# A hybrid decoder step: three dense projections fed with the unnormalised residual, scaled where they leave PSUM

**Profiler page.** How to read it: one execution, slowest core, us unless ns; L and a number is a source line. 1 busy time by engine, 2 the same in 40 slices (tenths; PEclk the granted TensorE clock), 3 DMA queues, 4 the chain that set the end, 5 groups by cost and what they waited for, 6 DMA issues and landing times.

```text
span 1873.5 us, 27167 instructions
## 1 busy us (share of the span) xinstructions
PE 1743.0 (93%) x9882; PEld 1461.6 (78%) x9882; DVE 1288.8 (69%) x1413; ACT 988.3 (53%) x943; POOL 144.8 (8%) x226
## 2 busy tenths in 40 slices
PE   5999988899998987888999999999999999999993
PEld 4788886899998654377888888888888888888882
DVE  5874574555544434233988988889888898898982
ACT  3552240344432223113777777777777777777760
POOL 1340000000001343201000000000000000000000
PEclk8999898999999997896999999999999999999996
DMA  7313124355545999943999999999999999999962
GB/s 277 134 38 150 47 101 152 146 184 184 182 157 206 345 386 390 396 193 137 371 365 383 385 366 398 375 370 385 373 389 370 368 392 377 385 368 370 393 253 59
DMA packets 92749, 529.27 MB, mean 283 GB/s; under 512 B 11305, under 2 KB 11498, under 8 KB 39922
## 3 DMA queue, kind: packets, MB, share of 16 engines
q1 hardware_dynamic: 77984, 474.33, 65.7%
q0 software_dynamic: 14528, 53.46, 8.2%
q10 hardware_dynamic: 146, 0.29, 0.1%
HBM read 513.38 MB, written 14.65 MB: 282 GB/s over the span
## 4 chain that ended last, share of the span: by engine, by line
PE 82%; DVE 7%; SPq 3%; issue 3%; DMA 2%; ACT 2%; POOL 0%; POOLq 0%; ACTq 0%; DVEq 0%
PE bank L1072 16%; PE bank L1074 16%; PE bank L1073 16%; PE bank L551 6%; PE bank L552 6%; PE bank L553 5%; PE bank L792 3%; SPq L459 2%; PE bank L1109 1%; SPq L457 1%; PE bank L663 1%; DMA ring<-in_k_pages 1%; PE bank L983 1%; DVE ring L1743 1%; DVE w_lo L1574 1%
## 5 line engine op out<-in xcount | busy, mean ns | idle before, releaser
L1973 DVE TENSOR_TENSOR w_lo<-raw_w,w_hi 128x2048 fp32r<-128x2048 f32 x336 | 768.8, 2290 | 114.7 <-ACT w_hi L1369 112.7
L1369 ACT ACTIVATE w_hi<-raw_w 128x2048 fp32r<-128x2048 f32 x336 | 644.8, 1920 | 307.3 <-PE bank L1074 246.9
L1072 PE MATMUL bank<-w_hi,xe_hi 128*128 128x512 f32 x896 | 353.6, 395 | 1.8 <-DVE xe_lo L2036 1.8
L1074 PE MATMUL bank<-w_hi,xe_lo 128*128 128x512 f32 x896 | 349.7, 390 | 0.0
L1073 PE MATMUL bank<-w_lo,xe_hi 128*128 128x512 f32 x896 | 349.2, 390 | 0.0
L552 PE MATMUL bank<-fh_lo,w_hi 128*128 128x264 f32 x704 | 201.7, 287 | 0.0
L1072 PEld LDWEIGHTS bank<-w_hi,xe_hi 128*128 128x128 f32 x896 | 168.6, 188 | 35.9 <-issue 1.8
L1074 PEld LDWEIGHTS bank<-w_hi,xe_lo 128*128 128x128 f32 x896 | 168.5, 188 | 35.9
L1073 PEld LDWEIGHTS bank<-w_lo,xe_hi 128*128 128x128 f32 x896 | 168.8, 188 | 33.8
L1072 PE MATMUL bank<-w_hi,aT_hi 128*128 128x512 f32 x448 | 176.7, 394 | 0.0
L1074 PE MATMUL bank<-w_hi,aT_lo 128*128 128x512 f32 x448 | 174.7, 390 | 0.0
(11 more groups left out here) (371 smaller groups left out, 2347.4 us busy)
## 6 DMA issues: line engine op xcount, KB each, us to landing
raw_w<-in_moe SPq DMA_DIRECT2D x336, 1024.0 KB, 6.0
raw_w<-in_ffn_w SPq DMA_DIRECT2D x42, 1024.0 KB, 4.8
raw_w<-in_gdn_in SPq DMA_DIRECT2D x16, 1024.0 KB, 6.1
ring<-in_k_pages SPq DMA_DIRECT2D x64, 256.0 KB, 13.1
ring<-in_k_pages POOLq DMA_DIRECT2D x64, 256.0 KB, 6.5
ring<-in_v_pages SPq DMA_DIRECT2D x64, 256.0 KB, 12.0
ring<-in_v_pages POOLq DMA_DIRECT2D x64, 256.0 KB, 5.9
ring<-in_att_in SPq DMA_DIRECT2D x4, 2048.0 KB, 7.9
```

Of the source, the lines that this page charges most:

```text
L1072: mm(out, hi, move_hi, start=first, stop=False)
L1074: return mm(out, lo, move_hi, start=False, stop=last)
L1369: A(w_hi[:, p % SPLIT, :], raw_w[:, p % RAW, :], ACT.Copy).then_inc(split_hi, 1)
L1973: V.tensor_tensor(w_lo[:, p % SPLIT, :], raw_w[:, p % RAW, :], w_hi[:, p % SPLIT, :].bitcast(F32), ALU.subtract).then_inc(split_lo, 1)
```

**Old kernel.**

- time, median of 3 runs: 1878.48 us (1877.05 to 1880.79)
- span of the profiled execution: 1873.5 us
- TensorE matmul busy: 1743.0 us, 93%
- VectorE busy: 1288.8 us, 69%
- ScalarE busy: 988.3 us, 53%
- GpSimd busy: 144.8 us, 8%
- DMA, whole span: 529.27 MB, 283 GB/s
- share of the chain that ended last: PE 82%, DVE 7%, SyncE's queue 3%, issue 3%, DMA 2%, ACT 2%

**Task.**

```python
def rmsnorm(x, g):
    y = x * lax.rsqrt(jnp.mean(x * x, axis=-1, keepdims=True) + EPS)
    return y * g

def swiglu(h, w_gate, w_up, w_down):
    return (jax.nn.silu(h @ w_gate) * (h @ w_up)) @ w_down

# layer 0, for the prompt and for the samples
h = h + gdn_mixer(rmsnorm(h, norm_mix[0]), ...)    # h @ w_in (1024 x 4112), short conv of 4 taps, silu,
                                                   # l2norm of q and k, gated delta rule, @ w_out
h = h + swiglu(rmsnorm(h, norm_ffn[0]), ...)       # width 3584
# layer 1
h = h + moba_mixer(rmsnorm(h, norm_mix[1]), ...)   # h @ w_in (1024 x 2048), rotary, past K and V read by page
h = h + moe_swiglu(rmsnorm(h, norm_ffn[1]), ...)   # top 2 of 8 experts
y = rmsnorm(h, norm_final)
```

**Modification.** The three in-projections no longer wait for their norm. ScalarE forms the high part straight from the residual with the norm's gain as its scale, VectorE the rest, and TensorE multiplies these. The token's inverse root is applied by VectorE where a product leaves PSUM: on every row block of DeltaNet's in-projection, on the gate product of SwiGLU and on the output of its down-projection (the up product stays unscaled until then), and on every block of the attention's in-projection. The sums of squares and the small product for the gates now stand in TensorE's queue behind the first block of products. In the start, the parameters are loaded ahead of the constants and the convolution's state comes later, and the first weight piece is split in two halves. In the convolution the copy out of PSUM goes from ScalarE to VectorE, the first tap and the squares of q and k from VectorE to ScalarE. The first two units of the attention's weights have a home of their own, laid over ring space, so one load of the ring (the last quarter of the attention's in-weights, with SyncE's page loads behind it in the queue) also waits until they are used.

```diff
-        rms = raw[:, 0, CONV_W - 1:]
+        rms_in = ring[:, SLOTS - 1, 64:64 + T]
+        rms_row = [rms_in] + [raw[:, 0, CONV_W - 1:]] * 4
+        rms_bank = [7, 3, 3, 3, 3]
+        x_hi = (gh_hi, ffn_hi, fh_hi)
...
+        def squares_home(i, k):
+
+            if i == 0:
+                return nrm[:, H + k, :]
+            if i == 1:
+                return zT[:, k, :]
+            if i == 2:
+                return scr[:, 48 * T - 3 * T + T * (k % 3):48 * T - 3 * T + T * (k % 3 + 1)]
+            return hT[:, k, :]
...
+        def att_unit(n, part):
+
+            if n < 2:
+                return first_units[:, n, part, :]
+            return a_units[:, n % ATT_UNITS, part, :]
...
                 if n - C_AIN < F_RAW // 2:
-                    eng.wait_ge(split_lo, IN_PIECES + PIECES - F_RAW + 2 * (n - C_AIN + 1))
+                    eng.wait_ge(split_lo, IN_SPLITS + PIECES - F_RAW + 2 * (n - C_AIN + 1))
                 else:
                     eng.wait_ge(f_used, PIECES)
+                if n == C_AIN + F_RAW // 2:
+                    eng.wait_ge(aproj, 2)
...
             sp.dma_start(xT[:, :, :], x_in).then_inc(x_loaded, 16)
+            sp.dma_start(prm[:, :], prm_in).then_inc(prm_loaded, 16)
             sp.dma_start(cst[:, :], cst_in).then_inc(prm_loaded, 16)
-            sp.dma_start(prm[:, :], prm_in).then_inc(prm_loaded, 16)
-            sp.dma_start(conv_prev[:, :, :, :], conv_in).then_inc(prm_loaded, 16)
             for p in range(IN_PIECES):
+                if p == 3:
+                    sp.dma_start(conv_prev[:, :, :, :], conv_in).then_inc(late_loaded, 16)
                 if p >= RAW:
-                    sp.wait_ge(split_lo, p - RAW + 1)
+                    sp.wait_ge(split_lo, p - RAW + 2)
...
-            pe.wait_ge(prm_loaded, 48)
-            norm_sums(0)
...
-            for k in range(KT):
-                pe.wait_ge(normed, k + 1)
-                last = mm(bank[4][0:2 * H, 0:T], w_small[:, k, :], hT[:, k, :], start=(k == 0), stop=(k == KT - 1))
-            last.then_inc(small_ready, 1)
...
+                if c == 0:
+                    norm_sums(0)
+                    for k in range(KT):
+                        last = mm(bank[4][0:2 * H, 0:T], w_small[:, k, :], xT[:, k, :], start=(k == 0), stop=(k == KT - 1))
+                    last.then_inc(small_ready, 1)
...
             for f in range(FT):
                 hi, lo = weight_tiles(f)
                 if f >= 2:
-                    pe.wait_ge(f_act, f - 1)
+                    pe.wait_ge(f_act, 2 * (f - 1))
                 for up in range(2):
+                    if f == 0 and up == 1:
+                        norm_sums(1, [KT - 2, KT - 1])
+                    if f == 1 and up == 1:
+                        pe.wait_ge(root, 2)
                     for k in range(KT):
                         if f == 0 and up == 0:
                             pe.wait_ge(fh_lo_set, KT + k + 1)
                         i = KT * up + k
                         last = stationary_mm(bank[2 * (f % 2) + up][:, 0:T], hi[:, i, :], lo[:, i, :],
-                                             fh_hi[:, k, :], fh_lo[:, k, :], k == 0, k == KT - 1)
+                                             ffn_hi[:, k, :], fh_lo[:, k, :], k == 0, k == KT - 1)
...
-            norm_sums(2, [KT - 2, KT - 1])
...
+                if c == 0:
+                    norm_sums(2, [KT - 2, KT - 1])
...
+            def gained_hi(i, k):
+
+                A(x_hi[i][:, k, :], xT[:, k, :], ACT.Copy, scale=gain[:, i, k:k + 1]).then_inc(fh_hi_set, 1)
...
+            act.wait_ge(x_loaded, 16)
+            for k in range(KT):
+                gained_hi(0, k)
+            act.wait_ge(piece_full[0], 16)
+            A(w_hi[:, 0, 0:D], raw_w[:, 0, 0:D], ACT.Copy).then_inc(split_hi, 1)
+            A(w_hi[:, 0, D:2 * D], raw_w[:, 0, D:2 * D], ACT.Copy).then_inc(split_hi, 1)
+            split_in(1)
             norm_root(0)
-            for k in range(KT):
-                act.wait_ge(normed, k + 1)
-                A(gh_hi[:, k, :], hT[:, k, :], ACT.Copy).then_inc(fh_hi_set, 1)
-            for p in range(SPLIT):
-                split_in(p)
-            act.wait_ge(normed, KT)
...
-                    act.wait_ge(proj, c + 1)
-                    if c >= 2:
-                        act.wait_ge(conv_done, c - 1)
-                        act.wait_ge(raw_saved, c - 1)
-                    A(raw[:, c % 2, CONV_W - 1:], bank[c % 4][:, 0:T], ACT.Copy).then_inc(raw_ready, 1)
+                    act.wait_ge(raw_ready, c + 1)
+                    A(qkv[:, c, 0:NPR], raw[:, c % 2, 0:NPR], ACT.Copy, scale=conv_w[:, c, 0:1]).then_inc(tapped, 1)
                 if c >= 1:
                     act.wait_ge(conv_done, c)
                     A(qkv[:, c - 1, 0:NPR], qkv[:, c - 1, 0:NPR], ACT.Silu).then_inc(silu_done, 1)
+                    if c - 1 < 2 * H:
+                        act.wait_ge(silu_done, c)
+                        A(nrm[:, c - 1, 0:NPR], qkv[:, c - 1, 0:NPR], ACT.Square).then_inc(qk_sq, 1)
...
-            act.wait_ge(outp, KT)
+                A(w_hi[:, (p + 1) % SPLIT, :], raw_w[:, p % F_RAW, :], ACT.Copy).then_inc(split_hi, 1)
+
             act.wait_ge(core_done, 1)
             split_f(0)
+            for k in range(2):
+                act.wait_ge(out_added, k + 1)
+                gained_hi(1, k)
+            split_f(1)
+            for k in range(2, KT):
+                act.wait_ge(out_added, k + 1)
+                gained_hi(1, k)
+            act.wait_ge(outp, KT)
+            split_f(2)
...
             def silu_f(f):
-                act.wait_ge(f_used, f + 1)
-                if f >= F_ACTS:
-                    act.wait_ge(f_lo_set, f - F_ACTS + 1)
-                A(f_tmp[:, f % F_ACTS, :], bank[2 * (f % 2)][:, 0:T], ACT.Silu).then_inc(f_silu, 1)
+                act.wait_ge(f_act, 2 * f + 1)
+                A(f_tmp[:, f % F_ACTS, :], f_tmp[:, f % F_ACTS, :], ACT.Silu).then_inc(f_silu, 1)
 
             def hi_f(f):
-                act.wait_ge(f_act, f + 1)
+                act.wait_ge(f_act, 2 * f + 2)
...
             for n in range(2):
                 split_a(n)
+            for k in range(KT):
+                act.wait_ge(f_added, k + 1)
+                gained_hi(2, k)
+            for n in range(2, 4):
+                split_a(n)
             norm_root(2)
-            for k in range(KT):
-                act.wait_ge(normed, 2 * KT + k + 1)
-                A(fh_hi[:, k, :], hT[:, k, :], ACT.Copy).then_inc(fh_hi_set, 1)
-            split_a(2)
...
-                act.wait_ge(aproj, 2 * c + 2)
-                A(aq[:, c, :], bank[6 + c % 2][:, 0:T], ACT.Copy).then_inc(aproj_sb, 1)
...
-            def norm(i, beside=lambda k: None):
+                V.tensor_tensor(squares_home(norm_of[0], d), xT[:, d, :], xT[:, d, :], ALU.mult).then_inc(squares, 1)
+
+            norm_of = [0]
+
+            def inverse_root(i):
 
                 dve.wait_ge(root, i + 1)
-                link(V.reciprocal(rms, rms))
+                link(V.reciprocal(rms_row[i], rms_row[i]))
+                norm_of[0] = i + 1
+
+            def norm(i):
+
+                inverse_root(i)
                 for k in range(KT):
-                    V.scalar_tensor_tensor(out=hT[:, k, :], in0=xT[:, k, :], scalar=gain[:, i, k:k + 1], in1=rms,
+                    V.scalar_tensor_tensor(out=hT[:, k, :], in0=xT[:, k, :], scalar=gain[:, i, k:k + 1], in1=rms_row[i],
                                            op0=ALU.mult, op1=ALU.mult).then_inc(normed, 1)
-                    beside(k)
+
+            def rest_of_input(k, norms):
+
+                dve.wait_ge(fh_hi_set, KT * norms + k + 1)
+                V.scalar_tensor_tensor(out=fh_lo[:, k, :], in0=xT[:, k, :], scalar=gain[:, norms, k:k + 1],
+                                       in1=x_hi[norms][:, k, :].bitcast(F32), op0=ALU.mult, op1=ALU.subtract)\
+                    .then_inc(fh_lo_set, 1)
 
             dve.wait_ge(x_loaded, 16)
-            dve.wait_ge(prm_loaded, 48)
+            dve.wait_ge(prm_loaded, 32)
             dve.wait_ge(consts_set, 1)
+            for k in range(KT):
+                rest_of_input(k, 0)
+            V.tensor_tensor(w_small, w_small, gain[:, 0, :].unsqueeze(2).to_broadcast([P, KT, 2 * H]), ALU.mult)
             for d in range(KT):
                 square_x(d, x_loaded, 16)
-            norm(0)
-
-            def rest_of_input(k, norms):
-
-                hi = gh_hi if norms == 0 else fh_hi
-                dve.wait_ge(fh_hi_set, KT * norms + k + 1)
-                V.tensor_tensor(fh_lo[:, k, :], hT[:, k, :], hi[:, k, :].bitcast(F32), ALU.subtract).then_inc(fh_lo_set, 1)
 
...
+            dve.wait_ge(split_hi, 1)
+            V.tensor_tensor(w_lo[:, 0, 0:D], raw_w[:, 0, 0:D], w_hi[:, 0, 0:D].bitcast(F32), ALU.subtract).then_inc(split_lo, 1)
+            dve.wait_ge(split_hi, 2)
+            V.tensor_tensor(w_lo[:, 0, D:2 * D], raw_w[:, 0, D:2 * D], w_hi[:, 0, D:2 * D].bitcast(F32),
```

(114 more changed lines are left out.)

119 lines of the change are left out of this document (52 added, 67 removed).

**After the run.** The kernel now needs 0.95% less time.

The changed kernel takes 1859.17 us (median of 4 runs, 1857.06 to 1862.07) against 1877.76 us (median of 4, 1876.58 to 1880.79): ratio 0.9905, 95% interval 0.9891 to 0.9919, so 18.6 us faster, and between 15.2 and 20.5 us by the interval. The profiled execution of the changed kernel spans 1858.5 us, that of the kernel before 1873.5 us, 15.0 us apart. The profiled execution of before was one of its quicker ones: in all later runs the time is 1.7 us above the span, so 1873.5 us stands for about 1875.2 us, 2.6 us under the median.

A forecast was written before the change was run, and what follows sets the result against it. TensorE was taken as limited by three norm seams, elsewhere by its matmuls, and by DMA while pages load. 6 + 6.5 - 1.5 = 11 us faster gave 1867.5 us, 1860 to 1873 in 8 of 10 cases.

The forecast's parts named there:

- The start: DeltaNet's first product begins near 15 to 17 us, not 31.66; about 8 us handed back, 6 us gained.
- SwiGLU: Seam ahead of SwiGLU: TensorE's 5.5 us wait for the rest of the input and its last sums go; 6.5 us gained.
- the next stretch is all TensorE: SwiGLU's stretch behind its seam: limited by TensorE, with no further gain counted.
- The attention: Attention's seam: 5.5 us saved on TensorE, but DMA-bound pages set the time and SyncE's queue is held; 1.5 us lost.
- The other side: Convolution and pages: tap and square cost 12 us, pages 5, start's gain gone; 10 us slower, 1889 us; slower at 0.03.

**Why the prediction was wrong: SwiGLU's seam and the stretch behind it sized too small, a loss at the attention that no run shows.**

The main cause of the outcome is that two serial norms left TensorE's path, the one at the start and the one ahead of SwiGLU. With the start's norm alone put back the kernel took 5.3 us more, with SwiGLU's alone 4.5 us more, and with the norms of all three places put back and everything else of the change kept, 0.9995 (0.9986 to 1.0004) of the time before. By the stages of the two traces the start gave 4.8 us, the seam ahead of SwiGLU 7.4 us, SwiGLU behind it 1.4 us, and the stage in which the attention's K and V pages are loaded 1.6 us, with 0.2 us lost behind it: 15.0 us. The prediction was 11 us faster, 1867.5 us, with 1860 as its low end; the kernel took 1859.17 us, 18.6 us faster.

**The start: predicted 6 us, measured 4.8.** The prediction said that the first product would begin near 15 to 17 us instead of 31.66, and that some 8 us of it would be handed back, since the sums and the small product only move behind the first block. (Some 15 us less 8 are 7; it counted 6.) The first product began at 15.49 us, 16.2 us earlier. At the last product of the second block 8.0 us were left (31.1 against 39.1), so 8 handed back is right. The pace of the blocks didn't change: at the 25th of the 32 blocks it was 8.3 us (114.3 against 122.6). Then 3.5 us were lost that the prediction didn't have, down to 4.8 us at the out-projection. 1.3 us of it is a new wait of TensorE for VectorE's reciprocal of the q and k norms, which now stands behind the copy out of PSUM that VectorE took over; it leaves 7.0 us at the spreading of the second pair of these norms (122.93 against 129.88). The next part can be read from the clock. The seven microseconds from there in the changed kernel, and the five after 130 us in the kernel before:

```profile
123.00:130.00 7.00, 7.00 (x28) 6.12 (x28) 3.60 (x5) 2.79 (x4) 3.73 (x4) 0.52 0.55 53
```

```profile
130.00:135.00 5.00, 5.00 (x25) 4.60 (x26) 2.43 (x3) 2.61 (x4) 3.40 (x3) 0.66 0.49 49
```

The first is almost wholly the lower of the two levels, 1.2 GHz, after TensorE had been busy for 14.88 of the 19 us before; in the kernel before it had been busy for all of the same 19 us, and waited 2.9 us just ahead of the second window. By these shares the lower level takes 3.4 us of work in the first window and 1.7 us in the second. The delta rule's first part ran at 1.00 before and 0.91 after (17.8 us against 19.4 us), of which 1.0 us came back by the out-projection:

```profile
154.00:173.40 19.40, 16.85 (x130) 16.29 (x131) 12.78 (x40) 7.12 (x13) 0.00 (x0) 0.91 0.45 192
```

With the start's norm alone put back, the first product came at 27.66 us and the out-projection 4.2 us later than in the changed kernel. This term was 1.2 us too large.

**SwiGLU: predicted 6.5 us, measured 7.4 and 1.4 behind it.** This term was too small by 2.3 us, and it is the step that failed with a cause that the runs show. The prediction took the seam from TensorE's wait for the rest of the input, 5.5 us, and the sums ahead of it, and put what follows at nothing ("the next stretch is all TensorE"). 0.9 us is missing in the seam. There, from the last product of the out-projection at 340.32 us to SwiGLU's first at 348.12 us, stood also the split of the first weight piece, 1.92 us on ScalarE and 2.29 us on VectorE, ahead of the inverse root (1.72 us). The change makes the first splits while the out-projection runs, so the seam of 7.8 us went altogether. With SwiGLU's serial norm put back but ScalarE's split left early, the stretch was 5.4 us longer than in the changed kernel and not 7.4; the missing 2.0 us are that split. The other 1.4 us are the price of the idle time behind it: the first ten microseconds of SwiGLU ran at a granted clock of 0.76 before and 1.00 after. At 0.76 they hold 2.4 us less work; 0.9 us of the sums' matmuls now stand inside SwiGLU, and 1.5 us remain, where 1.4 were measured. With the serial norm back these ten microseconds ran at 0.83. The Trainium skill, page "TensorE: Matmul & The Clock Gate", section "What's actually happening", says that the throttled clock is the default state and that activity releases it; these windows agree.

**The attention: predicted 1.5 us lost, measured 1.6 us gained by the trace, and 0.8 us gained, which can't be told from nothing, by the measured times.** The prediction said that DMA was full from SwiGLU's end to the last page, so that TensorE's earlier start would buy nothing and the held load queue would cost 1.5 us. The step that failed is the first one: DMA was not full. The prediction had read 600 to 625 us and 706 to 790 us; most of what lies between, before:

```profile
620.00:700.00 80.00, 76.12 (x604) 52.25 (x602) 32.13 (x68) 20.86 (x42) 31.16 (x57) 1.00 1.00 362
```

Its share of 1.00 is near that of its neighbours, 1.03 and 1.04, but its rate is 362 GB/s against 390 behind it. In slices of 2 us the rate fell to 191 GB/s, while the queue waited 7.7 us for ring space freed by the splits of the attention's weights, which go at TensorE's pace. Starting TensorE 7 us earlier filled that hole (lowest slice 312), and holding the queue made the beginning of the stage slower (0, 66, 150 GB/s, where it was 123, 197, 428): mean rate over 80 us 353 before and 357 after, nothing to speak of. With the attention's part undone completely, serial norm and free queue, the hole came back in full and the kernel took 0.9909 (0.989 to 0.9929) of the time before against 0.9905 with it. With the queue freed and the norm left out of the path the kernel was 1.1 us faster than as changed. Both differences lie within the 3 to 4 us to which two such runs compare, so neither a small gain here nor the predicted loss of 1.5 us is shown. The Trainium skill, page "Perfetto Trace Analysis", section "Identifying the Most-Contended Engine", says that for DMA the bandwidth is to be read and not the occupancy, since 16 engines make occupancy misleading; this stage agrees, 1.00 at 362 GB/s and 1.04 at 390.

**The other side.** The prediction's strongest way to a slower kernel was that ScalarE's tap and square would lengthen the alternation with the weight splits by 12 us. They didn't: from the last product of the second block to that of the 25th, 83.2 us passed, where before it was 83.5 us. Nor was the moved work free. In the changed kernel, with the start's norm alone back and with all three back, some 3.5 us were lost between the 25th block and the out-projection against the kernel before (a lead of 8.3, 4.2 and 2.4 us became 4.8, 0.6 and -1.1 us), and the new wait of 1.3 us stands in all three. Against it stands what the new order of the first loads and the shorter chain gave: with the start's norm back the first product still came 4.0 us earlier. These two nearly cancel, so the start's 4.8 us look like the norm alone. How much of the 3.5 us the convolution's moved work costs, and how much the clock, no run separates.

**The range.** The sum was 4 us off by the traces: by 2.3 us at SwiGLU and 3.1 us at the attention, less 1.2 us at the start and 0.2 us behind the pages. The other 3.6 us between 15.0 and 18.6 us is that the profiled execution of before was quicker than its median by 2.6 us and the one after slower than its median by 1.0 us. A range that ended 7.5 us under the centre held the error of the sum but not both.

**How far the cause is shown.** With all three norms back the time is that of before, but partly by chance: the ring load that waits for the first attention block then waits 6.4 us longer than in the changed kernel (23.0 against 16.6 us), and the stage with the page loads lasted 203.9 us against 201.2 before, while SwiGLU's seam stayed 2.1 us shorter by the early split. The one case in which the norm ahead of the attention was back both ways, with that load held and not held, took 1863.33 and 1859.57 us. So the norms at the start and ahead of SwiGLU are worth 9.8 us of the 18.6 by the measured times with one of them put back, each good to 3 to 4 us, and the early split of the first piece 2.0 us by the trace; the rest is the sum of the page stage, the scatter of single executions and parts of the change that were not run alone.

What stays open as well: why bytes loaded earlier in the first half of the page stage reach its end only in part. With the first two weight units in the shared buffers, which frees the queue, the first 80 us moved 1.7 MB more than with the attention's norm put back as well, 4.3 us of loading, and the stage was 1.4 us shorter. Single traces can't settle it: with only the start's norm put back, this stage, unchanged in code, lasted 202.5 us, and with only SwiGLU's norm put back 197.6 us. For the same reason the 1.6 us that the stage gained between the two kernels may be scatter.

**What to carry to other kernels.**

Where a norm stands between two dense stages, multiply the unnormalised input and scale the product: what it is worth is the whole chain from the last product of one stage to the first of the next, so read that chain link by link, with the weight preparation in it, and add the stretch that runs at the lower clock behind the gap. Judge whether transfers are the limit by the bytes per second in short slices, against the best slice of the same trace, and not by the busy share; a hole in them names a wait that an earlier engine can close. A buffer taken from a load's space holds the whole queue behind that load, so count its wait against what the buffer brings; here it let TensorE start 0.4 us and not 2.7 us behind the stage before, took the mean load rate of the first 80 us from 373 to 357 GB/s, and the times with it and without it can't be told apart. And when everything is put back at once and the time returns, look whether it returns stage by stage: here three stages differed by 1 to 3 us each way.

**What the runs showed of the hardware that was not expected.**

A busy share of 1.00 of the DMA engines stood for 362 GB/s in one stretch and 1.04 for 390 in the next. And the time of the same kernel varies from execution to execution along with its mean granted clock: the kernel before took 1871.84 us at 0.955 and 1885.06 us at 0.946 on the same chip, 13 us for a hundredth of the clock, a spread near the size of the change itself.
